# A Hymba-style decoder layer on eight cores: the order of the attention's compressed groups and masked units, and its last tile

### Which function is being tuned?

```python
kc, vc = compressed keys and values, 127 blocks of 32 tokens, stride 16
s_c = qg @ kc * scale - slopes * distance
p_c = masked_softmax(s_c, d_c >= 0);  o_c = p_c @ vc
imp = sum over the group's heads of p_c @ overlap          # 32 blocks of 64 tokens
score = where(forced, 1e4, where(blk <= cur, imp, -1));  sel_idx = top_k(score, 8)
o_s = attention over the 8 selected blocks, causal
o_w = attention over a window of 512, causal
o = g[..., 0] * o_c + g[..., 1] * o_s + g[..., 2] * o_w
x = x + concat([lru_out, o * silu(nsa_z)]) @ w_out
```

### What was edited?

Four things change in the list and in the programs that walk it.

1. c groups come two tiles ahead of the tile that uses them instead of one. In the first tile the order becomes c0, w0, c1, s0, c2; the first c group's values follow two scores behind instead of four; and TensorE waits for 22 of the 24 norms ahead of the first score, for all of them ahead of the second.
2. In a w or s group the unit with the causal diagonal comes first, not last. With the far edge, which came first already, a w group's two masked units then stand side by side.
3. ST and TR, which share a bank, are kept at least three slots apart.
4. The last tile: its second and third add run on VectorE instead of GpSimd, its transpose follows three slots after its values instead of seven, and its output projection goes to two PSUM banks that held scores, first four matmuls of each half, then the rest.

```diff
-    seq = [("c", 0), ("c", 1), ("w", 0), ("s", 0)]
+    seq = [("c", 0), ("w", 0), ("c", 1), ("s", 0), ("c", 2)]
     for r in range(1, 16):
         seq.append(("w", r))
-        if r + 1 < 16:
-            seq.append(("c", r + 1))
+        if r + 2 < 16:
+            seq.append(("c", r + 2))
         seq.append(("s", r))
...
-            mine = [dict(kt=kt, mask="atri" if kt == i - 4 else "diag" if kt == i else None) for kt in range(max(0, i - 4), i + 1)]
+            mine = [dict(kt=kt, mask="atri" if kt == i - 4 else "diag" if kt == i else None) for kt in [i] + list(range(max(0, i - 4), i))]
         else:
-            mine = [dict(kt=kt, mask="diag" if kt == i else None) for kt in range(i + 1)]
+            mine = [dict(kt=kt, mask="diag" if kt == i else None) for kt in [i] + list(range(i))]
...
+            if item[0] in ("ST", "TR"):
+                if t < mb_from:
+                    at(mb_from, item)
+                    continue
+                mb_from = t + 3
             if item[0] == "OMS":
-                fill += [("OM", item[1], h, kc) for h in range(2) for kc in range(8)]
+                fill += [("OM", item[1], h, kc) for h in range(2) for kc in range(4 if item[1] == 15 else 0, 8)]
...
-            if not held and s_n - pv_n <= LAG:
+            if not held and s_n - pv_n <= (LAG if pv["grp"] > 1 else 2):
...
+                if p == 15 and pv["kind"] == "s":
+                    fill += [("OM", p, h, kc) for h in range(2) for kc in range(4)]
...
-                    at(t + 7, ("TR", p))
-                    at(t + 9, ("OMS", p))
+                    at(t + (7 if p < 15 else 3), ("TR", p))
+                    at(t + (9 if p < 15 else 3), ("OMS", p))
...
+        def om_bank(pos, h):
+            return PP if pos < 15 else PS[h]
...
-            pe.wait_ge(*v_nm.to(24))
+            pe.wait_ge(*v_nm.to(22))
...
+                    if u["idx"] == 1:
+                        pe.wait_ge(*v_nm.to(24))
...
+                        elif pos < 15:
+                            pe.wait_ge(*v_oe.to(om_n))
                         else:
-                            pe.wait_ge(*v_oe.to(om_n))
+                            pe.wait_ge(*a_e.to(n_units))
...
+                elif s[0] == "ADD" and s[1] == 15 and s[2] > 0:
+                    T = t_of(15, "s")
+                    if s[2] == 1:
+                        dve.wait_ge(*g_ad.to(ad_at[(15, 0)]))
+                        dve.tensor_tensor(T, T, t_of(15, "w"), ALU.add)._wait_ge(*v_ob.to(ev_of[(15, "s")])).then_inc(v_la.sem, 1)
+                    else:
+                        i = QORDER[15]
+                        dve.wait_ge(*p_tr.to(14))
+                        dve.tensor_tensor(cattm[1], T, siluz[:, i * 512:(i + 1) * 512], ALU.mult)._wait_ge(*v_la.to(1)).then_inc(v_la.sem, 1)
```

More of the change, by code:

```diff
@@ L254, in attn_slots @@
     owner = {u["grp"]: (u["pos"], u["kind"]) for u in units}
-    t = s_n = pv_n = om_from = pv_from = 0
+    t = s_n = pv_n = om_from = pv_from = mb_from = 0
     while pv_n < n_units or due or fill:
         for item in sorted(due.pop(t, []), key=lambda e: e[0] != "TK"):
+            if item[0] in ("ST", "TR"):
[3 more added lines that the diff above has]
+                mb_from = t + 3
             if item[0] == "OMS":
-                fill += [("OM", item[1], h, kc) for h in range(2) for kc in range(8)]
+                fill += [("OM", item[1], h, kc) for h in range(2) for kc in range(4 if item[1] == 15 else 0, 8)]
             else:
@@ L545, in build @@
         g_ad = sig("g_ad")
+        v_la = sig("v_la")
         p_tr = sig("p_tr")
@@ L558, in build @@
         tr_at = {s[1]: k + 1 for k, s in enumerate([s for s in aslots if s[0] == "TR"])}
-        ad_at = {s[1:]: k + 1 for k, s in enumerate([s for s in aslots if s[0] == "ADD"])}
+        ad_at = {s[1:]: k + 1 for k, s in enumerate([s for s in aslots if s[0] == "ADD" and (s[1] < 15 or s[2] == 0)])}
         oe_at = {s[1:]: k + 1 for k, s in enumerate([s for s in aslots if s[0] == "OE"])}
         BRANCH = {"c": 0, "s": 1, "w": 2}
+        def om_bank(pos, h):
+            return PP if pos < 15 else PS[h]
         def t_of(pos, kind):
@@ L748, in tensor_program @@
                     pe.wait_ge(*mb_free)
-                    pe.wait_ge(*g_ad.to(ad_at[(pos, 2)]))
+                    pe.wait_ge(*(g_ad.to(ad_at[(pos, 2)]) if pos < 15 else v_la.to(2)))
                     for c in range(4):
@@ L768, in tensor_program @@
                         lhs = catn[pos % 3][:, (kc - 4) * 128:(kc - 3) * 128]
-                    mm = pe.matmul(PP, lhs, w_outb[:, kc, h * 512:(h + 1) * 512], start=(kc == 0), stop=(kc == 7))
+                    mm = pe.matmul(om_bank(pos, h), lhs, w_outb[:, kc, h * 512:(h + 1) * 512], start=(kc == 0), stop=(kc == 7))
                     if kc == 7:
@@ L1002, in vector_program @@
                     dve.wait_ge(*d_xre[pos % 2].to(pos // 2 + 1))
-                    dve.tensor_tensor(X, X, PP, ALU.add)._wait_ge(*p_om.to(n)).then_inc(v_oe.sem, 1)
+                    dve.tensor_tensor(X, X, om_bank(pos, h), ALU.add)._wait_ge(*p_om.to(n)).then_inc(v_oe.sem, 1)
         def gpsimd_program(pool):
@@ L1068, in gpsimd_program @@
                         pool.affine_select(v, v, [[0, 8], [sg, 128]], ALU.is_ge, 0.0, base=b0, channel_multiplier=-sg).then_inc(g_mk.sem, 1)
-                elif s[0] == "ADD":
+                elif s[0] == "ADD" and (s[1] < 15 or s[2] == 0):
                     pos, k = s[1:]
```

### Where does the old version spend its time?

How to read it: one execution, slowest core, us unless ns; L and a number is a source line. 1 busy time by engine, 2 the same in 40 slices (tenths; PEclk the granted TensorE clock), 3 DMA queues, 4 the chain that set the end, 5 groups by cost and what they waited for, 6 DMA issues and landing times.

```text
span 558.7 us, 10091 instructions; the slowest of 8 cores (552.5 to 558.7 us)
## 1 busy us (share of the span) xinstructions
PE 450.9 (81%) x3613; PEld 232.0 (42%) x3613; DVE 272.3 (49%) x600; ACT 384.4 (69%) x489; POOL 231.5 (41%) x208
## 2 busy tenths in 40 slices
PE   1468777689587999996587686797989989898985
PEld 0123333244244465442253443454545455454552
DVE  0366667997737001433513437425465453556523
ACT  2276869579168326997488376586878979788880
POOL 3124655366349850000307306236153644445451
PEclk9987979899698999999588699798999989899999
DMA  6897800001803401122900012122112112222023
GB/s 159 145 268 147 225 0 1 2 2 12 138 9 67 96 1 39 39 67 60 231 3 1 2 39 71 45 76 77 60 41 92 65 51 76 77 73 81 19 96 114
DMA packets 11373, 40.04 MB, mean 72 GB/s; under 512 B 1942, under 2 KB 2326, under 8 KB 10398
## 3 DMA queue, kind: packets, MB, share of 16 engines
q1 hardware_dynamic: 8414, 29.05, 16.2%
q0 software_dynamic: 2912, 10.34, 11.4%
HBM read 39.77 MB, written 8.39 MB: 86 GB/s over the span
## 4 chain that ended last, share of the span: by engine, by line
PE 56%; DVE 21%; ACT 10%; issue 7%; DMA 3%; POOL 2%; DVEq 0%; SPq 0%; ACTq 0%; POOLq 0%
PE ps L618 16%; PE ps L716 9%; PE ps L769 8%; PE ps L735 8%; PE ps L613 4%; ACT A L863 4%; PE ps L714 4%; DVE catT L897 3%; DVE A L965 3%; DVE A L873 2%; DMA A<-w_in 2%; DMA A<-xg 2%; DVE catT L1003 1%; DVE A L915 1%; DVE catT L906 1%
## 5 line engine op out<-in xcount | busy, mean ns | idle before, releaser
L863 ACT ACTIVATE A<-ps 128x1024 bf16<-128x1024 f32 (+1 forms) x222 | 213.9, 1031 | 66.5 <-PE ps L716 40.8
L618 PE MATMUL ps<-A 128*128 128x512 bf16 x512 | 122.7, 395 | 24.2 <-DVE catT L897 10.6
L735 PEld LDWEIGHTS ps<-vtok,A 128*128 128x128 bf16 x1648 | 75.2, 102 | 58.8 <-issue 31.1
L716 PE MATMUL ps<-A 128*128 128x512 bf16 x272 | 85.7, 398 | 9.3 <-DVE A L991 7.2
L735 PE MATMUL ps<-vtok,A 128*128 128x65 bf16 x1648 | 81.2, 199 | 11.8 <-DVE A L965 7.9
L618 PEld LDWEIGHTS ps<-A 128*128 128x128 bf16 x512 | 50.6, 100 | 90.3 <-issue 35.9
L1068 POOL TENSOR_SCALAR_AFFINE_SELECT A<-A 128x1024 bf16<-128x1024 bf16 x44 | 47.6, 1091 | 87.1 <-ACT A L863 87.0
L958 DVE TENSOR_SCALAR small<-ps 128x8 f32<-128x8 f32 x48 | 7.9, 164 | 113.9 <-PE ps L735 99.3
L769 PE MATMUL ps<-A,catT 128*128 128x512 bf16 x128 | 42.5, 394 | 5.7 <-DVE catT L1003 5.6
L714 PE MATMUL ps<-A 68*128 68x512 bf16 x140 | 45.4, 412 | 1.7 <-ACT A L863 1.4
L769 PE MATMUL ps<-A 128*128 128x512 bf16 x128 | 40.7, 379 | 0.0
(11 more groups left out here) (102 smaller groups left out, 604.1 us busy)
## 6 DMA issues: line engine op xcount, KB each, us to landing
A<-xg SPq DMA_DIRECT2D x16, 512.0 KB, 11.3
catT<-xn SPq DMA_DIRECT2D x16, 512.0 KB, 3.5
y<-catT SPq DMA_DIRECT2D x16, 512.0 KB, 2.6
A<-w_in POOLq DMA_DIRECT2D x5, 1024.0 KB, 11.1
A<-w_out POOLq DMA_DIRECT2D x1, 2048.0 KB, 17.8
A<-A SPq DMA_DIRECT2D x6, 256.0 KB, 2.9
A<-w1k POOLq DMA_DIRECT2D x1, 1024.0 KB, 9.7
A<-w1v POOLq DMA_DIRECT2D x1, 1024.0 KB, 16.0
```

Source lines behind the costliest of these rows:

```text
L618: mm = pe.matmul(bank, wv[:, kc, off:off + 128], xb[kc][:, tgs(tg)], start=(kc == 0), stop=(kc == 7))
L716: mm = pe.matmul(o, Kt[g][:, kt * 128:(kt + 1) * 128], Qg[g][:, qc], start=True, stop=True)
L735: mm = pe.matmul(OB[:, g * 512 + j * 65:g * 512 + (j + 1) * 65], P[:, c0:c0 + 128], vtok_v[:, 0 if u["kind"] == "s" else 1, u["kt"], g, :] ...
L863: act.activation(PT[u["idx"] % N_PT][ks, :], SB[u["idx"] % 2][ks, :], AF.Exp, scale=0.125)._wait_ge(*p_s.to(u["idx"] + 1)).then_inc(a_e.se ...
```

### What were the times without the change?

| | |
|---|---|
| three runs | 563.15, 560.00, 577.19 us; median 563.15 |
| the profiled execution | 559.84 us; span of its slowest core (4) 558.7 us |
| TensorE busy, weights | 450.9 us (81%), 232.0 us (42%) |
| ScalarE, VectorE, GpSimd busy | 384.4 us (69%), 272.3 us (49%), 231.5 us (41%) |
| TensorE's mean granted clock, core 4 | 0.921 of 2.4 GHz |
| DMA | 40.0 MB, 72 GB/s in the mean |

### What was expected?

TensorE was taken to bound the attention, waiting because of VectorE's queue order and then running at a lowered clock. Start 6.0, middle 6.0 and tail 1.8 sum to 13.8 off 559.84: 546.0 us, range 535 to 554.

### Did it help?

The changed kernel took 540.0 us in the median of its runs beside 561.7 for the kernel before on the same chip. So it is faster by 3.8%, and the forecast of 546.0 was six us too high: inside the range of 535 to 554, but at the lower edge of the 540 to 551 that belonged to the forecast itself. The lines of the changed kernel are numbered as its own: 728, 730, 732 are scores (712, 714, 716 before), 748 and 751 values (732, 735), 760 the selection transpose (744), 767 the result transpose (751), 787 the output projection (769), 976 to 983 the read-out (958 to 965), 990 to 1001 the top-k, 1009 and 1024 the two copies (991, 997), 1095 a mask (1068).

The account below looks back on a forecast made before the run.

Parts of the forecast that it names:

- rival A: Whole attention: removed waits get no successors and the clock stays up; 535.8 us, chance 0.13.
- Start: Start of the attention: earlier first score and first selected score; 6.0 us won, between 3.0 and 8.0.
- -1.0 and the +0.5: Start, after the first selected score: selected group's first values wait for a read-out, -1.0; scores may run faster, +0.5.
- Middle: Later tiles: score and transpose waits go, less successor waits, plus clock; taken as 6.0 us, bounds -1 and 14.
- Spacing ... hidden: Transposes sharing a bank: three slots apart moves a few by one slot, hidden by scores in between; counted nothing.
- "-4.5" and "-2.0": Middle, waits on VectorE's read-outs coming back: 1.5 us in each of three tiles; 2.0 in the third tile.
- +1.4: Middle: shorter waits leave TensorE's clock up more often; half of the fifth tile's 2.7 us loss regained.
- Masks first: Masked units at the groups' front: same number of masks, few value groups ever waited for one; counted nothing.
- Tail: After the last exponential: values start 1.2 us earlier, the rest to the end takes 0.6 less; 1.8, between 0.7 and 2.5.
- B: Middle: each selection wait is replaced by an equal read-out wait, only start and tail gains remain; 552.0 us, chance 0.20.
- C: Window groups' paired masks: each blocks a two-input VectorE instruction for 0.84 us, 6.7 more; 552.7 us, chance 0.07.
- D: All 14 tiles: top-k of the group two ahead delays read-outs, 21.0 us lost; slower, 561.7 us, chance 0.05.

Follow-up runs that it names:

- small masks: Changed kernel with every GpSimd mask cut to one column per head, leaving out nearly all masking; ratio 0.9439 to the kernel before, 528.9 us.
- one group ahead: Changed kernel with the old order of groups (c groups one tile ahead, values four scores behind for all); ratio 0.9898 to the kernel before, some 555.5 us.

### Why was the prediction right, and where it was not?

The sign held. The sum was 13.8 where 21.9 were won in the traces, since each of its terms was too small. The range held the time because it reached down to rival A; the forecast's own steps stopped six us short of it.

**Start: 6.0 forecast, 8.0 measured.** Norms and order worked as told: the first score stands 1.99 ahead of the last normalised q (1.83 forecast), the second 0.15 behind it (0.2). The chain was 1.5 shorter than summed: c values at +1.81 for +2.2, from there to the transpose 4.60 for 5.23, from there to the score 1.57 for 2.1. Against the -1.0 and the +0.5 that were to follow, the stretch from the 8th to the 27th exponential took as long as before: TensorE idled 0.9 more in it (0.35 of it the wait at 281.00), and about as much came back by the clock. The low stretch ended 9.6 to 12.5 us behind the last normalised q on the eight cores, where the forecast was 278 - 263.93 = 14.1. The prediction named a low stretch that ends "much sooner" as a sign of being wrong; it came in part.

**Middle: 6.0 forecast, 11.6 measured; here three steps failed.** What went was sized rightly, 10.9 for 11.3: the copies' 3.2 are gone and the bank's 9.2 fell to 1.5. But the prediction gave both to the two tiles ahead. The step "Spacing ... hidden" failed: with the order alone 4.2 us of the bank's waits stay, and in the changed kernel without the spacing 6.0. The successors were too large and of the wrong kind: forecast "-4.5" and "-2.0", and values' waits of about 13; the rows have 8.7. Idle time fell by 8.2, so 2.7 came back for 6.5, and that mostly as transposes that wait for the top-k (2.4 to 5.2 in the middle), which the prediction had put at 0, since they "keep their distances of four slots". The clock was too small: +1.4 forecast, 3.4 measured, with two of the four short stretches of the later tiles gone where the prediction put 0. The fifth tile's stretch was halved, as told; the third tile's stayed.

**Masks first: 0, measured 0.2 in the middle.** The kernel with the masks last shows it. But "only two value groups ever waited for one" was no measure of what a mask costs: masks lengthen VectorE's work by 9.8 us, and cutting them is worth 12.3 us of the middle. The Trainium skill, page "SBUF — State Buffer", section "Who interferes with whom", says that a VectorE instruction with two SBUF inputs contends with a GpSimd instruction that reads SBUF, and that issue order decides which of the two blocks; the trace agrees (line 994 took 0.94 as it started 0.23 after a mask at 299.59, and 0.225 in the mean with small masks):

```profile
299.59 1.09 POOL L1095 TENSOR_SCALAR_AFFINE_SELECT A<-A 128x1024 bf16<-128x1024 bf16 x1
299.82 0.94 DVE L994 TENSOR_TENSOR score<-score,cfs 128x64 f32<-128x64 f32 x1
```

**Tail: 1.8 forecast, 2.3 measured.** The mask's 1.2 measured 1.2. The adds took 0.69 as taken; "0.6 less" was 1.1, since the output matmuls began at +3.6 and ran 24 in 5.34 us for 5.7.

**Rivals.** A (start 8.0, middle 14, tail 2.0; 535.8) is nearer in each term than the forecast, and in the sum: of the two cases the less likely one was the better. B fell for the whole change, but it is just what the kernel with one group ahead shows: spacing removes one wait and an equal one follows. C fell, as the three lines sum to 25.3 us before and 26.4 after, though its mechanism is there. D fell: 16 waits for read-outs of 0.5 in the mean, not 1.4 in each of 14 tiles. What stays open is how the middle's last 4.3 us divide between the spacing (1.6 to 4.1) and the masks' place (0 to 2.7), and by which path the masks' 12.3 arise: VectorE's lengthened instructions are shown, but not how much of the time runs through them, as GpSimd's queue is shorter in that kernel too.

### What carries over to other kernels?

Sum up the waits that an edit removes, but look for which other edit keeps their place free: spacing alone won nothing, the order alone two thirds of the middle, the two together all of it. Where a wait of one to two us stands in a dense stretch, ask what the clock does behind it: removing 3.3 us of such idle time returned 7.3 in the median core, and some 6.7 of the whole by the ratios 0.9618 and 0.9499. And where a queue's distances are counted in slots, compare each with the chain that it has to cover: three more slots ahead of one transpose, whose result was needed far later, brought the last exponential forward by another 7.4 us.

### What did the runs show of the hardware that was not expected?

There are sixty masks of 1.09 us on GpSimd that hardly anything waits for (1.2 us in two places). Cutting them to one column per head took 12.3 us off a middle of 231.1, of which 5.4 is TensorE's idle time and 6.9 what it had run slower: it stood at 1.2 GHz for 8.5 us of the middle in the median, 23.9 with the masks. By the ratios, 0.9618 and 0.9439, the whole was shortened by some 10 us. And eight cores that run the same program reach the last exponential at times up to 6.2 us apart in the changed kernel (254.9 to 261.1 us after q) and 1.9 before (276.7 to 278.6): in the stretch from 320 to 360 us one core was granted 1.00 and another 0.91, and the slowest core is the metric.
